# Router logits from the residual sums, tile 0's norms on ScalarE between two layers, and the first expert chunk's low part on GpSimd

**Profile.** The page is one execution under the profiler, slowest core; times in us unless marked ns, Lnnn a source line. Parts: engine busy times, 40 slices in busy tenths (PEclk is TensorE's granted clock), DMA queues, the critical chain, the costliest instruction groups (busy, mean ns, idle before and its releaser), DMA issues. The chain is left out here.

```text
span 774.9 us, 9643 instructions
## 1 busy us (share of the span) xinstructions
PE 672.7 (87%) x3630; PEld 537.5 (69%) x3630; DVE 568.9 (73%) x795; ACT 341.5 (44%) x537; POOL 60.2 (8%) x37
## 2 busy tenths in 40 slices
PE   1498999899499999999756999988967999999991
PEld 1398987679386666666446998876956766666650
DVE  5898986788886767677486996777688866665527
ACT  5345346621555545453223355374155445454520
POOL 3001000601000000001010000043010000000001
PEclk9999999999589999999956899999977999999995
DMA  8999857021729999998942993360162899999711
GB/s 348 381 324 381 303 196 279 18 76 52 281 89 343 393 376 390 387 367 316 368 166 62 318 360 149 99 229 0 56 245 81 289 396 396 365 351 328 261 55 57
DMA packets 81694, 192.39 MB, mean 248 GB/s; under 512 B 10980, under 2 KB 42980, under 8 KB 81636
## 3 DMA queue, kind: packets, MB, share of 16 engines
q1 hardware_dynamic: 75232, 184.73, 65.0%
q10 hardware_dynamic: 6408, 6.96, 2.8%
HBM read 190.60 MB, written 1.05 MB: 247 GB/s over the span
## 5 line engine op out<-in xcount | busy, mean ns | idle before, releaser
L1104 DVE TENSOR_TENSOR e_lo<-e_ring,e_hi 128x2048 fp32r<-128x2048 f32 x64 | 146.6, 2290 | 73.3 <-ACT e_hi L688 73.2
L688 ACT ACTIVATE e_hi<-e_ring 128x2048 fp32r<-128x2048 f32 x64 | 122.1, 1907 | 4.2 <-DMA e_ring<-in_w 4.2
L1963 PE MATMUL bank<-e_ring,hT 128*128 128x512 f32 x256 | 116.9, 600 | 4.2 <-ACT hT L919 4.2
L1908 PE MATMUL bank<-e_hi,us_hi 128*128 128x512 f32 x256 | 101.5, 404 | 0.0
L1908 PE MATMUL bank<-e_hi,us_lo 128*128 128x512 f32 x256 | 98.4, 393 | 0.0
L1963 PEld LDWEIGHTS bank<-e_ring,hT 128*128 128x128 f32 x256 | 48.9, 192 | 53.8 <-issue 51.7
L1628 PE MATMUL bank<-w_hi,u_hi 128*128 128x256 f32 (+2 forms) x224 | 67.8, 302 | 18.4 <-DVE u_lo L1098 15.8
L999 DVE SCALAR_TENSOR_TENSOR mod_acc<-ada_ring,c_col,mod_acc 128x1024 f32<-128x1024 f32 x59 | 74.2, 1279 | 12.0 <-DMA ada_ring<-in_w_ada 11.4
L1908 PE MATMUL bank<-e_lo,us_hi 128*128 128x512 f32 x256 | 69.1, 392 | 0.0
L1628 PE MATMUL bank<-w_lo,u_hi 128*128 128x256 f32 (+2 forms) x224 | 66.9, 299 | 0.0
L1628 PE MATMUL bank<-w_hi,u_lo 128*128 128x256 f32 (+2 forms) x224 | 66.8, 298 | 0.0
(11 more groups left out here) (282 smaller groups left out, 1364.2 us busy)
## 6 DMA issues: line engine op xcount, KB each, us to landing
e_ring<-in_w SPq DMA_DIRECT2D x128, 512.0 KB, 5.9
e_ring<-in_w SPq DMA_DIRECT2D x32, 1024.0 KB, 7.7
ada_ring<-in_w_ada SPq DMA_DIRECT2D x59, 512.0 KB, 8.1
w_ring<-in_w_in SPq DMA_DIRECT2D x20, 1024.0 KB, 7.6
ada_open<-in_w_ada SPq DMA_DIRECT2D x37, 512.0 KB, 8.7
w_ring<-in_w_out SPq DMA_DIRECT2D x8, 1024.0 KB, 5.0
w_ring<-in_w_in SPq DMA_DIRECT2D x2, 1056.0 KB, 7.4
ln_gb<-in_ln_g ACTq DMA_DIRECT2D x4, 512.0 KB, 5.5
```

What stands on the lines that cost most here:

```text
L688: nc.scalar.activation(e_hi[slot][:], e_ring[E_RAW[c % len(E_RAW)]][:], ACT.Copy).then_inc(e_hi_ready, 1)
L1104: V.tensor_tensor(e_lo[slot][:], e_ring[slot][:], e_hi[E_HIGH[c % len(E_HIGH)]][:].bitcast(F32), ALU.subtract).then_inc(e_lo_ready, 1)
L1908: return pe.matmul(dst, u[:, k, cols], w[:, :, k % (KC // 2), :], start=start, stop=stop)
L1963: mm = pe.matmul(bank[banks[half]][:, :], hT[:, c * P:(c + 1) * P], w[:, c, half * 512:(half + 1) * 512], start=(start and c == 0), stop=( ...
```

**Starting point.**

- median of 3 runs: 776.06 us (774.76 to 778.26)
- the profiled execution: 776.79 us
- its span, first to last instruction: 774.9 us
- busy: TensorE, VectorE, ScalarE, GpSimd: 87%, 73%, 44%, 8%
- mean granted TensorE clock: 0.928 of full
- mean DMA rate: 248 GB/s

**Computes.**

```
u   = LN(x) * (1 + scale1) + shift1
mix = concat(latent attention, mLSTM, gated conv, differential attention)(u @ W_in) @ W_out
x   = LN(alpha * x + gate1 * mix) * ln1_g + ln1_b
u2  = LN(x) * (1 + scale2) + shift2
s   = sigmoid(u2 @ w_router)        choose the best of 4 groups of experts by the sum of its
                                    two best s + b_router, then 2 of its 4 experts, weights s
moe = sum over the chosen experts of weight * (silu(u2 @ w1) * (u2 @ w3)) @ w2
x   = LN(alpha * x + gate2 * moe) * ln2_g + ln2_b
```

**Modification.** Four things are done.

1. **Logits from the residual sums.** TensorE transposes x's sums (before the post-norm) as soon as a tile's are there, tile 0's between the first and second quarter of tile 1's output projection; ScalarE evicts them in two plain copies of 512 columns. GpSimd makes four tables of 16 columns from w_router, the second modulation and ln1's gain and shift (the latter through two new small transfers into `ln_col`). TensorE sums the tables with a matrix of ones (`table_sums`) and multiplies the turned sums with the first table; VectorE puts the logits together from these, both means and both roots in ten operations of 16 columns. The sigmoid waits for that, not for the router. The order of VectorE's work on both tiles is written out anew, with the second norm of tile 1 behind the logits and its low part behind the choice of groups.
2. **The first chunk's low part** moves from VectorE to GpSimd, behind the last root. SP starts the first five chunks one by one from the first quarter of tile 1's output projection on.
3. **The second post-norm**: VectorE makes both tiles' sums first; tile 0's mean and variance come from ScalarE (`moments`), and in layer 0 also tile 0's entry norm. Both tiles are turned before the first projection step, and both are evicted half by ScalarE, half by VectorE.
4. **`load_w(1, 0)`** stands ahead of expert 15's two W_ada loads.

The diff, cut to its core (`...` where lines are left out):

```diff
-                sp.wait_ge(*Y(mix_done, 2 * W_OUT_TILES))
                 for c in range(len(E_RAW)):
+                    sp.wait_ge(*Y(mix_done, min(W_OUT_TILES + 1 + c, 2 * W_OUT_TILES)))
                     load_up(l, c)
                 for e in range(N_EXP):
                     for c in (2 * e + 5, 2 * e + 6):
                         if c < N_CHUNKS:
                             load_up(l, c)
+                    if e == N_EXP - 1 and l < DEPTH - 1:
+                        load_w(l + 1, 0)
                     for i in ada_beside(l, e):
...
+                pool.wait_ge(*Y(cols2_in, 32))
+                pool.wait_ge(small_in, 16 * 16 * (l + 1))
+                pool.wait_ge(const_in, 16 * 3)
...
+                nc.gpsimd.tensor_tensor(tables[:, :, 2, :], w_rt[:], column(mcol[:, 1, 1, :]), ALU.mult).then_inc(table_step, 1)
...
+                nc.gpsimd.tensor_tensor(tables[:, :, 0, :], tables[:, :, 2, :], column(ln_col[:, 0, :]), ALU.mult)
+                nc.gpsimd.tensor_tensor(tables[:, :, 1, :], tables[:, :, 2, :], column(ln_col[:, 1, :]),
+                                        ALU.mult).then_inc(table_ready, 1)
                 for t in range(NT):
                     root(3 + 2 * t, slice(t, t + 1))
-                    root(4 + 2 * t, slice(t, t + 1))
+                    root(4 + 2 * t, slice(4 + t, 5 + t))
+                pool.wait_ge(*Y(e_hi_ready, 1))
+                nc.gpsimd.tensor_tensor(e_lo[E_RAW[0]][:], e_ring[E_RAW[0]][:], e_hi[E_HIGH[0]][:].bitcast(F32),
+                                        ALU.subtract).then_inc(e_lo_ready, 1)
...
+                if l < DEPTH - 1:
+                    pool.wait_ge(seam_var, 1)
+                    nc.gpsimd.tensor_tensor(rstd[:, 0:1], var[:, 0:1], neg_half[:, 0:1], ALU.pow).then_inc(entry_rstd, 1)
+                    entry_root(NT + 1, 1)
...
+            def moments(t, chain_sem, done):
...
                 total, less, squares = (entry_sums[:, t, i:i + 1] for i in range(3))
...
+                nc.scalar.activation(xn[:, t, :], x_sb[:, t, :], ACT.Copy, accum_out=total).then_inc(chain_sem, 1)
+                act.wait_ge(chain_sem, done + 1)
+                nc.scalar.activation(less, total, ACT.Copy, scale=-1.0 / D).then_inc(chain_sem, 1)
+                act.wait_ge(chain_sem, done + 2)
+                nc.scalar.activation(xn[:, t, :], x_sb[:, t, :], ACT.Square, bias=less, accum_out=squares).then_inc(chain_sem, 1)
+                act.wait_ge(chain_sem, done + 3)
+                return nc.scalar.activation(var[:, t:t + 1], squares, ACT.Copy, scale=1.0 / D, bias=LN_EPS)
...
+            def evict_sums(t):
+                act.wait_ge(*Y(mix_done, 2 * W_OUT_TILES))
+                for half in range(2):
+                    act.wait_ge(*Y(xt_done, (NT + t) * KC + 4 * half + 4))
+                    nc.scalar.activation(uT[:, 4 * half:4 * half + 4, t * P:(t + 1) * P],
+                                         bank[4 + 2 * t + half][:, :].rearrange("p (k s) -> p k s", k=4),
+                                         ACT.Copy).then_inc(ut_act, 1)
...
-                evict_x(4, 1, 0)
+                evict_sums(0)
                 up_high(l, 0)
-                evict_x(4, 1, 1)
+                evict_sums(1)
+                up_high(l, 1)
+                act.wait_ge(*Y(logit_ready, 1))
+                nc.scalar.activation(score[:].rearrange("p t e -> p (t e)"), rt[:, 98:130], ACT.Sigmoid,
+                                     scale=-1.0).then_inc(score_ready, 1)
                 norm_high(1)
...
                 ln_load(0, "ln2_g")
                 ln_load(1, "ln2_b")
-                act.wait_ge(*Y(logits, NT))
-                nc.scalar.activation(score[:], bank[0][:, 0:NT * N_EXP].rearrange("p (t e) -> p t e", t=NT),
...
+                act.wait_ge(M.summed, 1)
+                moments(0, M.norm_act, 0).then_inc(var_ready, 1)
+                if l < DEPTH - 1:
+                    less, offset = entry_sums[:, 0, 1:2], entry_sums[:, 0, 3:4]
+                    act.wait_ge(*Y(x_done, 1))
+                    moments(0, M.norm_act, 3).then_inc(seam_var, 1)
+                    act.wait_ge(entry_rstd, NT + 1)
+                    nc.scalar.activation(offset, less, ACT.Copy, scale=rstd[:, 0:1]).then_inc(M.norm_act, 1)
+                    act.wait_ge(M.norm_act, 7)
+                    nc.scalar.activation(xn[:, 0, :], x_sb[:, 0, :], ACT.Identity, bias=offset,
+                                         scale=rstd[:, 0:1]).then_inc(seam_ready, 1)
...
-            def post_norm(t, gate, half_done, nth, ln_wait):
+            def gated_sums(t):
...
+                    dve.wait_ge(*Y(moe_done, (1, 3, 3, 4)[2 * t + half]))
                     part = slice(half * 512, (half + 1) * 512)
...
+                    link(V.tensor_tensor(xn[:, t, part], bank[2 * t + half][:, :], gate_row[:, 1, part], ALU.mult))
+                    ins = V.scalar_tensor_tensor(out=x_sb[:, t, part], in0=x_sb[:, t, part], scalar=ALPHA,
+                                                 in1=xn[:, t, part], op0=ALU.mult, op1=ALU.add)
+                    if t == 0 and half == 1:
+                        ins.then_inc(M.summed, 1)
+                    else:
+                        link(ins)
+            def shift_out(t, nth):
                 dve.wait_ge(*Y(rstd_ready, nth))
-                return V.scalar_tensor_tensor(out=x_sb[:, t, :], in0=xn[:, t, :], scalar=rstd[:, t:t + 1],
-                                              in1=ln_gb[:, 1, :], op0=ALU.mult, op1=ALU.add)
+                V.scalar_tensor_tensor(out=x_sb[:, t, :], in0=xn[:, t, :], scalar=rstd[:, t:t + 1],
+                                       in1=ln_gb[:, 1, :], op0=ALU.mult, op1=ALU.add).then_inc(x_done, 1)
...
-                    for t in range(NT):
...
                     dve.wait_ge(*Y(mcol_ready, 1))
-                    evict_x(0, 0, 1)
...
-                    low_part(1)
+                for t in range(NT):
+                    evict_x(t)
+                    dve.wait_ge(*Y(ut_act, (t + 1) * KC // 2))
+                    dve.wait_ge(*Y(ut_dve, (t + 1) * KC // 2))
+                    low_part(t)
+                w_low(l, 1)
...
+                def gated(t, half):
+                    dve.wait_ge(*Y(mix_done, 4 * t + 2 * half + 2))
...
+                    return V.tensor_tensor(xn[:, t, part], bank[2 * t + half][:, :], gate_row[:, 0, part], ALU.mult)
+                def summed(t, half):
+                    part = slice(half * 512, (half + 1) * 512)
+                    ins = V.scalar_tensor_tensor(out=x_sb[:, t, part], in0=x_sb[:, t, part], scalar=ALPHA,
...
+                def first_norm(t):
+                    variance(t)
...
+                    dve.wait_ge(*Y(rstd_ready, 3 + 2 * t))
                     dve.wait_ge(*Y(xt_done, (NT + t + 1) * KC))
...
-                    variance(t)
+                    dve.wait_ge(v, chain[0])
+                    link(V.bn_aggr(mv2[:, t, :], st[:, t, :, :].rearrange("p a b -> p (a b)")))
+                    V.tensor_scalar(var[:, 4 + t:5 + t], mv2[:, t, 1:2], LN_EPS, None, ALU.add).then_inc(var_ready, 1)
...
+                def second_norm(t):
                     dve.wait_ge(*Y(rstd_ready, 4 + 2 * t))
-                    normalise(t).then_inc(xn_ready, 1)
+                    V.tensor_scalar(xn[:, t, :], x_sb[:, t, :], mv2[:, t, 0:1], rstd[:, 4 + t:5 + t], ALU.subtract,
+                                    ALU.mult).then_inc(xn_ready, 1)
...
+                link(gated(0, 0))
+                summed(0, 0)
+                if l < DEPTH - 1:
+                    for i in range(ADA_SLOTS, ADA_EARLY):
+                        ada_step(ADA_AT["next"] + i)
+                link(gated(0, 1))
+                summed(0, 1)
+                first_norm(0)
+                gated(1, 0).then_inc(v, 1)
+                chain[0] += 1
+                second_norm(0)
+                dve.wait_ge(v, chain[0])
+                summed(1, 0)
+                norm_low(0)
+                link(gated(1, 1))
+                summed(1, 1)
+                first_norm(1)
+                lg = [rt[:, 98 + t * N_EXP:98 + (t + 1) * N_EXP] for t in range(NT)]
...
+                def on_both(step):
...
+                dve.wait_ge(*Y(logits, NT))
+                on_both(lambda t: V.tensor_scalar(lg[t], of_g, mv[:, t, 0:1], None, ALU.mult))
+                on_both(lambda t: V.tensor_tensor(lg[t], lg[t], raw[t], ALU.subtract))
+                on_both(lambda t: V.scalar_tensor_tensor(out=lg[t], in0=lg[t], scalar=rstd[:, t:t + 1], in1=of_b,
+                                                         op0=ALU.mult, op1=ALU.subtract))
+                on_both(lambda t: V.scalar_tensor_tensor(out=lg[t], in0=of_scale, scalar=mv2[:, t, 0:1], in1=lg[t],
+                                                         op0=ALU.mult, op1=ALU.add))
+                dve.wait_ge(*Y(rstd_ready, 6))
+                for t in range(NT):
```

(64 more changed lines are left out.)

139 lines of the change are left out of this document (58 added, 81 removed).

**Estimate beforehand.** TensorE's idle time in routing, between the layers and in the tail was taken as the bound; gains of 1.3 + 15.5 + 2.2 = 19.0 us from 776.06 gave 757 us, range 747 to 766.

**Outcome.** The kernel now needs 2.6% less time.

| | before | after |
|---|---|---|
| median | 775.70 us (774.76 to 778.26) | 754.81 us (753.62 to 758.45) |
| ratio to before | | 0.9737 (0.9701 to 0.9773) |
| the profiled execution, its span | 776.79 us, 774.9 us | 758.45 us, 756.6 us |
| mean granted TensorE clock | 0.928 | 0.944 |

20.9 us (2.6%) were gained; forecast were 19.0. The profiled execution of the changed kernel is the slowest of its four, so its span shows 18.3 of them. In the changed code the norm of tile 1 is L1475, the first gating and sum are L1445 and L1449, GpSimd's root and subtraction L596 and L639, the transposes of the sums L1971, the router L1985, the columns and the turns of layer 1's entry L1692 and L1709, the projection L1732.

The account below looks back on a forecast made before the run.

Parts of the forecast that it names:

- The hold: Routing: GpSimd's first-chunk subtraction, 4.5 us, makes VectorE's second norm of tile 1 wait until 581.0 to 581.9.
- 15 to 16 us after the last gating: Routing, sign of being right: the choice of groups starts about that long after the last gating.
- rival (a): Routing: VectorE is not held, or comes first; 3.7 us more gained in each layer, 749.6 us; chance 0.2.
- 0.4 to 1.3 us: Routing: how much earlier the choice of groups starts in a layer, with the second norm held.
- The tables' meeting with VectorE: Layer 0: GpSimd's four table products push VectorE's modulation steps by 0 to 2 us; 0.5 taken.
- Between the layers: From layer 0's last down product into layer 1's projection: 15.5 us gained (10 to 18), step 1 starting 11.7 us sooner.
- I expect most of that back: Layer 1's projection: most of the 5.3 us lost to a low clock from 420 to 438 returns.
- half clock after the second projection step: Layer 1's projection: TensorE at half rate beyond that step, set as a sign of the prediction being wrong.
- rival (b): Between layers: weights still late or clock falls again; gain 8 us instead of 15.5, 764.5 us; chance 0.15.
- The tail: After the last experts: VectorE loses statistics, aggregation, variance and a root wait; 2.2 us gained (1 to 3).
- (c): Layer 1's projection: TensorE stays at 1.2 GHz, making the kernel slower, up to 45 us more, 802 us; chance 0.02.
- (d): Layer 1: work only moved, low parts or loads set the projection's pace, routing gives nothing; 773 to 778 us; chance 0.03.

Follow-up runs that it names:

- low_on_dve: The changed kernel with the first chunk's low part back on VectorE, behind tile 1's low part and the choice of groups: 755.33 us, 0.9725 of before.
- seam_only: The kernel before with only the change's second post-norm, layer 1 entry and load order; routing and first chunk's low part as before: 761.01 us, 0.9824 of before.
- again: The changed kernel run once more without any edit: 757.10 us, 0.9753 of the kernel before.
- again_2: The changed kernel run a third time without any edit, on another chip: 757.47 us, 0.9762 of the kernel before.
- late_chunks: The changed kernel with the first five chunks loaded only when the whole output projection is done, as before: 759.33 us, 0.9784 of the kernel before.

**Why the prediction was right.**

The time (757.0 for 754.8) and the sign are right, and so is the mechanism that was put in the middle of it. That the sum came within 2 us of the gain is in part luck: routing gave 3 to 4 us more than its term, and a delay that the sum did not have, nearly 3 us in layer 0, took them back in the profile. From before to after the two profiled executions differ by 18.3 us, in order of time: 2.8 lost up to the first gating, 3.7 gained in layer 0's routing, 1.6 in the experts behind it (the clock, see the last section), 13.9 from expert 14 to layer 1's first gating, 1.2 in layer 1's routing, 1.6 lost again behind it, 2.2 gained in the tail.

**The hold** came as worked out from the earlier trace rows. GpSimd began 8.2 to 8.9 us after the last gating (8.5 to 9.4 were forecast), and the choice came at 13.2 to 13.9 us (13.9 to 14.8 by the forecast's times). The signs were set higher than these times: a norm of 4 to 5 us was 3.3 to 3.9, since it came 1.1 to 1.7 us after GpSimd's start, and the choice "15 to 16 us after the last gating" counts from the old gating, which the forecast itself had moved by 1.0. Without the hold it comes at 10.0 to 10.2 (low_on_dve). So rival (a) fell: it had priced the free case about rightly (3.7 us a layer, 2.9 to 3.5 measured at the choice), but the case did not come. The Trainium skill (SBUF — State Buffer, "Who interferes with whom") is borne out three times: the instruction that issues second waits for the first one's end.

**The step that was mis-sized in routing** is the one that let "0.4 to 1.3 us" a layer be left, in all 1.3. It was 3.7 and 1.2, in the other two profiles 3.1 and 1.1, 3.2 and 2.1: together 4.2 to 5.2. The transposes of tile 0's sums cost 0.5 and 0.9, not 1.06 twice. GpSimd began early in its span or ahead of it, and the norm ended 0.55 us behind the subtraction, not a whole 0.81. The work behind the choice was put at nothing: the last `us_rest` starts 15.7 to 16.8 us after it over both layers, for 16.75 and 15.97 before and 16.6 in seam_only, which has the old routing, so what it gives or takes is inside the spread. The sum had a slip too: with 0.8 a layer and a push of 0.5 in layer 0 it is 1.1, not 1.3. The tables' meeting with VectorE was sized right: the three modulation steps beside them take 4.11 us for 3.67 (0.44; 0.5 taken).

GpSimd's and VectorE's timeline there, layer 0:

```profile
170.94 2.29 POOL L629 TENSOR_TENSOR arena<-w_rt,mcol 128x128 f32<-128x128 f32 x1 [8.95 <-DMA mcol<-arena]
173.19 1.38 POOL L630 TENSOR_TENSOR arena<-w_rt,mcol 128x128 f32<-128x128 f32 x1
```

```profile
170.68 2.28 DVE L1423 TENSOR_TENSOR w_lo<-w_ring,w_hi 128x2048 fp32r<-128x2048 f32 x1
172.88 4.11 DVE L1042 SCALAR_TENSOR_TENSOR mod_acc<-ada_ring,c_col,mod_acc 128x1024 f32<-128x1024 f32 x3
```

And GpSimd's in layer 1:

```profile
529.60 2.30 POOL L629 TENSOR_TENSOR arena<-w_rt,mcol 128x128 f32<-128x128 f32 x1 [8.94 <-DMA mcol<-arena]
531.86 0.40 POOL L630 TENSOR_TENSOR arena<-w_rt,mcol 128x128 f32<-128x128 f32 x1
```

In layer 0 the four products took 6.4 us, more than the 2 to 4 forecast, all of it ahead of the root that needs GpSimd next. But their own time is 0.40 us each, less than the 0.7 assumed: that is what the last three take in layer 1, where VectorE does nothing then. In layer 0 they take 1.38 each beside the modulation steps, and the first takes 2.3 us in both layers beside VectorE's low part, which had begun 0.24 us sooner. So the hold goes the other way as well, a cost that the forecast did not have; here nothing waited for the tables.

**Between the layers** 15.5 were forecast, of which 11.7 up to step 1 and 3.8 behind it. Step by step: the wait gave back 2.66 (3.1), the product 1.70 (1.87), the last group's low part came 4.2 us earlier against expert 14 (5.0), step 0 5.2 earlier (6.2), step 1 11.5 (11.7), since step 0 took 4.4 us and not 5.3. The rest was to come from "I expect most of that back", the 5.3 us of half clock, and whether it came depends on the execution. From step 1 to the end of the first 336 matmuls of the projection (fourteen steps) TensorE took 42.5 us before; it took 40.0 in the changed kernel's first profile, 38.5 in again and 40.3 in again_2, where the clock fell once more, and 36.9 in low_on_dve and late_chunks, where it did not. So 2.2 to 4.0 us came back in the first three and all 5.7 in the other two, and from expert 14 to the end of these steps the gain is 13.9, 16.1, 14.0, 17.2 and 17.1 us around the 15.5. TensorE is busy throughout in each; why the clock falls in one execution and not in another wasn't found.

The stage *between* shows 12.9 us in all of them alike (90.2 to 90.5), with the fall or without. It ends at an instruction of VectorE, and from step 1 to there VectorE has no wait that the profile shows, so it measures VectorE's list, the limit that the forecast had named; what the clock gives or takes shows only at layer 1's first gating, 13.9, 16.1 and 14.6 us earlier against expert 14 in the three profiles of the changed kernel. The sign "half clock after the second projection step" was set as one of being wrong, and it came in eight of the twelve profiles that have this seam and the new routing, without making the sum wrong. Of rival (b), the clock did fall again, and the weights still came late, by 1.84 us for ScalarE instead of 4.50; its price of 8 us for 15.5 did not come.

**The tail** was right to 0.03 us: 2.23 for 2.2. The signs for both came: a wait of 0.94 us before the last down product, step 1 4.4 us after step 0 without a wait, and the last shift 12.9 us after the tail's first gating. Rivals (c) and (d) fell: the full rate stands from 420 on, and the gain reached the end.

**What to carry to other kernels.**

A large operation of GpSimd is not "beside" VectorE: while it reads SBUF, the next VectorE operation with two inputs in SBUF waits for its end, however small it is, and so does a norm from SBUF to SBUF; here that took 2.9 to 3.5 us a layer of a gain that the rest of the change had made. Such work belongs in short pieces into VectorE's own waits (4.4 us better here), or on GpSimd where VectorE waits or reads PSUM (in late_chunks it holds nothing). And where an engine's list is in order, look at what stands behind a step that waits: the order of two loads was worth 4 us or more, and transposing both tiles ahead of the first projection step 6 or more. And before a few us of difference between two profiles are put down to an edit, compare the granted clock stretch by stretch: equal code differed by up to 3.5 us in one projection.

**What the runs showed of the hardware.**

A product of 128x24 was held 4.50 us by GpSimd, a shift of 128x1024 took 5.19 instead of 1.28; ten operations of 16 columns with one input in PSUM ran beside the subtraction in 0.25 to 0.38 us for two, as without it, and a reciprocal of 8 columns from SBUF to SBUF in its 0.19. A hold stands in the profile as a long duration of the held instruction, not as idle time before it.

VectorE holds GpSimd too. A product of 128x128 takes 0.40 us on GpSimd with VectorE idle, 1.38 beside VectorE's steps of 1024 columns with two inputs in SBUF, and 2.28 to 2.31 beside a subtraction of 2048 columns that had begun 0.24 us sooner and took its own 2.28, in each of the twelve profiles that have the tables.

In expert 0 the time from the last `us_rest` to the first `hT` is either 10.3 or 11.9 us, in 16 and 12 of the 28 cases (fourteen profiles, two layers). In all 12 cases of 11.9 TensorE's clock is 0.50 for 2 us or more of the stretch, in all 16 of 10.3 it is 1.00 throughout: 0.57 from 230 to 234 in the kernel before, 1.00 from 222 to 238 in again. Kernels with equal code differ in it (again and again_2 in layer 1), so 1.6 us of a difference between single profiles says nothing of an edit. The same holds for the two projections, where up to 35 matmuls of one profile ran at half the rate and next to none of another with equal code. What sets it wasn't found.
